# Hybrid decoder trunk on eight cores: planned free times for the shared buffers, and constant matmuls of 512 columns

### Which function is being tuned?

```python
def even_layer(h, ...):            # [A] short gated convolution || [B] RWKV-7 time mixing, 8 heads x 64
    proj = h @ w_in                # 1024 -> 4224
    ...
    y_a = a_b * conv_out * jax.nn.silu(a_z)
    ...
    def step(S, inp):              # wkv7_scan, over all tokens
        r_t, w_t, k_t, v_t, kk_t, a_t = inp
        sa = jnp.einsum('bhij,bhj->bhi', S, -kk_t)
        S = (S * w_t[:, :, None, :] + sa[..., None] * (kk_t * a_t)[:, :, None, :]
             + v_t[..., None] * k_t[:, :, None, :])
        return S, jnp.einsum('bhij,bhj->bhi', S, r_t)
    ...
    out = jnp.concatenate([y_a, y_b], axis=-1) @ w_out

def odd_layer(h, ...):             # [C] causal pooling || [D] chunked spatial gating, chunk 128
    proj = h @ w_in                # 1024 -> 2560
    ...
    mixed = jnp.einsum('gts,bnsgc->bntgc', w_s, vc) + spatial_b[:, :L].T[:, :, None]
    ...
    out = jnp.concatenate([y_c, y_d], axis=-1) @ w_out

def reference(...):
    for layer in range(DEPTH):
        hp, hs = rmsnorm(xp, norm_w[layer]), rmsnorm(xs, norm_w[layer])
        ...
        xp, xs = xp + op, xs + osm
```

### Which lines change?

Three parts. (1) Plan.step keeps the planned time at which each shared buffer comes free (FREES) and lets the engine that first writes it (TAKES) start no earlier. (2) All hand-over times become 0.1 us, and step vh is described as GpSimd's work after a delay. (3) Constant matmuls into the ring become 512 columns wide; a free ring bank is taken for them even while a chain is under way, and py gets the 128-column ones only where none is free. Their number is rounded to the nearest for a target of activity, in which a wide one counts 0.2133 for 0.22 us and a narrow one 0.055 for 0.08 us.

```diff
-    ... "vh": "V.59|G.57", ...
+    ... "vh": "V.59|D.35 G.57", ...
-HOPS = dict(P=0.2, A=0.13, V=0.15, G=0.15)
+HOPS = dict(P=0.1, A=0.1, V=0.1, G=0.1)
-KEEP, KEPT = 0.08, 0.055
+WIDE, NARROW, ROUND = (0.22, 0.2133, 1), (0.08, 0.055, 3), 0.5
+TAKES = {"nsq": ("A", "b"), "nmm": ("P", "ps"), "k2": ("A", "b0"), "j1": ("V", "b1"), "lora": ("AV", "qs"), "k1": ("AV", "qs"), "r1": ("AV", "qs"),
+         "v1": ("AV", "qs"), "cx": ("P", "px"), "sx2": ("P", "px"), "cy": ("P", "py"), "sx4": ("P", "py"), "vh": ("V", "Hp"), "a1": ("A", "g0"),
+         "a2": ("V", "g2"), "a3": ("A", "g1"), "e0": ("A", "g0"), "e1": ("A", "g1"), "e2": ("A", "g2"), "sx0": ("A", "g0"), "sx5": ("VG", "g1 g2")}
+FREES = {"nmm": ("P", "b"), "ks": ("P", "b0"), "jb": ("P", "b1"), "lora": ("V", "qs"), "kx": ("V", "qs"), "rx": ("V", "qs"), "vx_": ("V", "qs"),
+         "vh": ("VG", "px Hp"), "sx3": ("A", "px"), "e0": ("A", "py"), "nfin": ("V", "ps"), "a4": ("V", "g0 g1 g2"), "e5": ("V", "g0 g1 g2"),
+         "sx4": ("P", "g0"), "sxb": ("P", "g1 g2")}
...
     def step(self, k, since=0.0, small=False, **kw):
+        parts, held = TAKES.get(k, ("", ""))
+        held = max([since] + [self.freed.get(name, 0.0) for name in self.names(held, kw)])
+        if "P" in parts:
+            since = held
...
+                if x == "D":
+                    t += w
+                    continue
+                if x in parts:
+                    t = max(t, held)
...
+                done[x] = t
...
+        parts, frees = FREES.get(k, ("", ""))
+        for j, name in enumerate(self.names(frees, kw)):
+            self.freed[name] = done[parts[min(j, len(parts) - 1)]]
...
+    def names(self, text, kw):
+        return ["b%d" % (kw["kk"] % 2) if name == "b" else kw["ps"][0] if name == "ps" else name for name in text.split()]
...
     def keep(self, until):
...
-        n = min(int((BUSY - busy) / KEPT), int((until - at) / KEEP))
-        if n < 3:
-            return
-        if self.chaining:
-            bank = None
-        elif self.open_banks and self.left.get(self.open_banks[0], 0.0) <= at:
-            bank = (self.open_banks[0], self.turns.get(self.open_banks[0], -1) + 1)
+        if self.open_banks and self.left.get(self.open_banks[0], 0.0) <= at:
+            bank, (keep, kept, least) = (self.open_banks[0], self.turns.get(self.open_banks[0], -1) + 1), WIDE
+        elif self.chaining:
+            bank, (keep, kept, least) = None, NARROW
         else:
             return
+        n = min(int((BUSY - busy) / kept + ROUND), int((until - at) / keep))
+        if n < least:
+            return
         self.steps.append(dict(k="keep", i=len(self.steps), n=n, ps=bank, at=dict.fromkeys("AVG", at)))
-        self.at["P"] += n * KEEP
-        self.array.append((at, at + n * KEEP, KEPT / KEEP))
+        self.at["P"] += n * keep
+        self.array.append((at, at + n * keep, kept / keep))
...
-            out = M.ps[s["ps"][0]][:, 0:128] if s["ps"] else M.ps["py"].rearrange("p (q c t) -> p q c t", q=2, t=CH)[:, :, 3, :]
+            out = M.ps[s["ps"][0]] if s["ps"] else M.ps["py"].rearrange("p (q c t) -> p q c t", q=2, t=CH)[:, :, 3, :]
             for _ in range(s["n"]):
-                mm(out, lhsT=M.onesb, rhs=M.identb if s["ps"] else M.identb.rearrange("p (q t) -> p q t", q=2), start=True, stop=True)
+                mm(out, lhsT=M.onesb, rhs=M.cb[:, 0:512] if s["ps"] else M.identb.rearrange("p (q t) -> p q t", q=2), start=True, stop=True)
```

More of the change, by code:

```diff
@@ L321 @@
 SETS = dict([(k, LN_EXP) for k in ("nfin", "p4", "k3", "e4", "d3")] + [(k, SILU_TANH) for k in ("lorb", "pt", "e1", "a3", "m1", "vz")])
-HOPS = dict(P=0.2, A=0.13, V=0.15, G=0.15)
+HOPS = dict(P=0.1, A=0.1, V=0.1, G=0.1)
+TICK = 1.0
 DRAIN = 0.0
@@ L356, in __init__ @@
         self.ended = 0.0
+        self.freed = {}
         self.lock = None
@@ L404, in step @@
         kw["at"] = {}
+        done = {}
         for way in WAYS.get(k, ()):
@@ L517, in lay @@
             for x in P.at:
-                P.at[x] += 1.0
+                P.at[x] += TICK
             P.idle += 1
-            assert P.idle < 4000, len(live)
+            assert P.idle < 100000, len(live)
 def until(P, *tests):
```

### What does the profiler show before the change?

The page is one execution under the profiler, slowest core; times in us unless marked ns, Lnnn a source line. Parts: engine busy times, 40 slices in busy tenths (PEclk is TensorE's granted clock), DMA queues, the critical chain, the costliest instruction groups (busy, mean ns, idle before and its releaser), DMA issues.

```text
span 2249.0 us, 63954 instructions; the slowest of 8 cores (2237.9 to 2249.0 us)
## 1 busy us (share of the span) xinstructions
PE 1884.6 (84%) x23311; PEld 1135.2 (50%) x23311; DVE 1360.3 (60%) x2669; ACT 1249.2 (56%) x2591; POOL 367.1 (16%) x474
## 2 busy tenths in 40 slices
PE   3788777888888798899989888788788889889998
PEld 1355555656545554444444555565554465444444
DVE  1565566556666646767556566654655664586666
ACT  3665677645666635552346566664566564566223
POOL 0012222223212200000002222322212221000000
PEclk8999898888998899999999899987898999999999
DMA  8120000110101255441461100110010033444207
GB/s 186 48 39 2 16 3 17 32 39 30 21 2 21 40 167 154 112 103 22 144 155 20 21 2 2 25 38 31 29 30 2 2 58 124 134 130 120 49 17 231
DMA packets 66741, 135.88 MB, mean 60 GB/s; under 512 B 9728, under 2 KB 21248, under 8 KB 62848
## 3 DMA queue, kind: packets, MB, share of 16 engines
q1 hardware_dynamic: 60384, 94.80, 13.3%
q0 software_dynamic: 6048, 36.98, 9.6%
HBM read 126.69 MB, written 42.04 MB: 75 GB/s over the span
## 4 chain that ended last, share of the span: by engine, by line
PE 55%; DVE 15%; ACT 14%; issue 12%; DMA 2%; SPq 1%; DVEq 0%; ACTq 0%; POOL 0%; POOLq 0%
PE p L1136 33%; PE p L1158 3%; DVE hT L1744 3%; ACT L1438 3%; PE p L1395 2%; ACT work L1464 2%; PE p L1230 2%; PE p L1241 2%; PE p L1367 1%; PE py L1158 1%; ACT work L1454 1%; PE p L1249 1%; DVE work L2034 1%; ACT work L1566 1%; PE px L1284 1%
## 5 line engine op out<-in xcount | busy, mean ns | idle before, releaser
L1136 PE MATMUL p<-hT,ws 128*128 128x512 bf16 (+2 forms) x4176 | 815.0, 351 | 68.3 <-DVE hT L1744 22.4
L1136 PEld LDWEIGHTS p<-hT,ws 128*128 128x128 bf16 x4176 | 380.5, 102 | 427.0 <-issue 128.5
L1438 ACT ACT_TABLE_LOAD x189 | 242.5, 1283 | 4.5 <-PEq L2264 1.1
L1475 ACT ACTIVATE work<-work 128x512 bf16<-128x512 f32 (+1 forms) x200 | 106.2, 560 | 131.2 <-DVE work L1753 37.2
L1158 PE MATMUL p<-cb 128*128 128x128 bf16 x1884 | 156.0, 249 | 4.0 <-issue 1.3
L2142 POOL TENSOR_TENSOR Hp<-Hsum,eend 128x128 f32<-128x128 f32 x128 | 64.9, 507 | 535.7 <-DVE Hsum L1875 529.5
L1158 PEld LDWEIGHTS p<-cb 128*128 128x128 bf16 x1884 | 137.9, 113 | 19.3 <-issue 11.3
L1136 PE MATMUL p<-yTa,ws 128*128 128x512 bf16 (+1 forms) x640 | 145.8, 351 | 0.0
L1136 PE MATMUL p<-yTb,ws 128*128 128x512 bf16 (+1 forms) x640 | 145.4, 350 | 0.0
L1454 ACT ACTIVATE work<-p,prm 128x512 f32<-128x512 f32 (+1 forms) x130 | 81.6, 628 | 103.1 <-PE p L1136 66.5
L1557 ACT CAST work<-p 128x512 bf16<-128x512 f32 (+1 forms) x168 | 97.1, 581 | 65.3 <-PE p L1230 64.6
(11 more groups left out here) (192 smaller groups left out, 3614.2 us busy)
## 6 DMA issues: line engine op xcount, KB each, us to landing
xd<-work SPq DMA_DIRECT2D x96, 256.0 KB, 2.3
work<-xd SPq DMA_DIRECT2D x96, 256.0 KB, 6.9
work<-xT SPq DMA_DIRECT2D x64, 256.0 KB, 8.0
ws<-w_even POOLq DMA_DIRECT2D x14, 1024.0 KB, 9.6
ws<-w_odd POOLq DMA_DIRECT2D x14, 1024.0 KB, 10.3
yT<-work SPq DMA_DIRECT2D x32, 256.0 KB, 2.9
ws<-w_even POOLq DMA_DIRECT2D x8, 768.0 KB, 8.9
Hs<-swkv SPq DMA_DIRECT2D x8, 512.0 KB, 3.6
```

The source lines that it names most:

```text
L1136: ins = mm(M.ps[ps[0]][:, cols], lhsT=M.WS[slot[0]][:, w0 + k * 128:w0 + (k + 1) * 128], rhs=src(k, sl), start=k == 0, stop=k == 7)
L1438: e.add_instruction(mybir.InstLoadActFuncSet(name=M.nc.get_next_instruction_name(), engine=mybir.EngineType.Activation, act_func_set_id=fu ...
L1475: A(out=M.b[k % 2][:, 0:n], in_=M.xb[tb % 2][:, k, 0:n], func=AF.Square).then_inc(*B.on("act_norm", ("sq",) + s["b"]))
```

### What were the times without the change?

| | |
|---|---|
| time, median of 3 | 2333.54 us (2251.7 to 2393.03) |
| profiled execution, its own time | 2250.02 us |
| its span, slowest core | 2249.0 us (cores 2237.9 to 2249.0) |
| TensorE matmul busy | 1884.6 us, 84% |
| VectorE, ScalarE, GpSimd busy | 60%, 56%, 16% |
| mean granted TensorE clock of the cores | 0.923 to 0.928 |
| chain of work that ended last | PE 55%, DVE 15%, ACT 14%, issue 12%, DMA 2% |

### What was expected?

The prediction took the even layers as bound by interleaved dependent steps and by TensorE running partly at its lower level. Its terms, 15 + 18 + 5 - 3 = 35 us, led from 2,250 to 2,215 us, range 2,165 to 2,280 us.

### What happened to the run time?

New time over old: 0.9904, so faster.

The changed kernel takes 2,228.7 us; the ratio to the kernel before is 0.9904 (95% interval 0.9881 to 0.9928), against executions of before that lie at 2,248 to 2,252 us. It is faster by about 21 us, near 1%, clear of the measurement's uncertainty, and 13.7 us above the point that was predicted.

The account below looks back on a forecast made before the run.

Parts of the forecast that it names:

- Wide constant matmuls raise the clock of the even stages by 0.02 and give 15 us: Even stages, some 1,300 us: clock up about 0.02, about 28 us of TensorE time, about 15 us off the end.
- The same columns cost a third less, or the same gaps hold more: Constant matmuls: 512 columns cost about 0.2 us, a third less time, or the same gaps hold more columns.
- Knowing the free times removes the one wait of 18.2 us, or 18 us like it: TensorE's wait behind a VectorE shift into a shared buffer: planned free times let other work in, 18 us gained.
- The small waits of the chain shrink by 5 us: TensorE's waits on the chain's copies, 41 us in sum: a few us, say 5, gained by the new order.
- Shorter hand-overs cost 3 us: Planned hand-overs between engines: shorter ones call steps ready before they are, so 3 us is taken off the gain.
- The terms of 15 and 18 us: Gains forecast from the even stages' higher clock (15 us) and from filling the one long TensorE wait (18 us).
- The strongest way to the other side: Order worse by chance, chain's 41 us of waits double: about 2,300 us; chance 0.11 for slower by over 2%.

### Why was the prediction wrong in its terms and right in its direction?

Where TensorE's time went, as a mean of the six cores of each profile in which every matmul has its record (us; other work is busy time less the constant matmuls; the clock is the mean of all eight cores):

| kernel | span | constant matmuls | other work | idle | clock |
|---|---|---|---|---|---|
| before | 2,246 | 241 | 1,641 | 364 | 0.926 |
| wide matmuls, old order | 2,246 | 263 | 1,633 | 350 | 0.929 |
| narrow matmuls, new order | 2,219 | 245 | 1,621 | 352 | 0.935 |
| the whole change | 2,222 | 264 | 1,615 | 343 | 0.937 |
| no constant matmuls, new order | 2,239 | 0 | 1,741 | 498 | 0.877 |

The main cause of the outcome is the new order of the steps, and not the wide constant matmuls: with the new order and the old constant matmuls the kernel took 0.9866 of the time of before, with the old order and the new constant matmuls 1.0006. Nothing in the runs shows that this order is better by a rule. With the kernel before changed in one number only, the planned hand-over between engines, it took 0.992, 1.006, 1.017 and 0.991 of its time for 0.10, 0.105, 0.12 and 0.15 us. The orders that such edits make spread over 2.6% of the time, and the change is one of the better ones. What in those orders decides was not isolated: that part of the cause stays open. Of the changed order, the edit of step vh was not taken alone; with the hand-overs of 0.10 us and neither it nor the free times, the kernel before took the 0.992 just named. All three plans with hand-overs of 0.10 us (the changed one, the same without the free times, and that of before with this one edit) lie between 0.987 and 0.992; whether that is more than chance was not tested.

1. **Wide constant matmuls raise the clock of the even stages by 0.02 and give 15 us: wrong, the first step that failed.** The clock did rise, from 0.89 to 0.94 and from 0.86 to 0.90 in two such stretches of the slowest cores, but most of it came with the order: the mean clock went from 0.926 to 0.935 with the new order and the old constant matmuls, and to 0.937 with both. The wide matmuls alone moved the mean clock by 0.003 (0.926 to 0.929) and the time by nothing. The term was also priced too high. The prediction took 0.02 of the even stages' clock as 15 us, 7.5 us for each 0.01, by applying TensorE's share of the chain that ended last (55%) to all of its time there. Taking away all the constant matmuls cost 0.06 of the mean clock and only 16 us (13 by the ratios to the kernel before), 2.7 us for each 0.01, net of what they delay themselves. TensorE's other work stretched by 125 us in the table above, and its constant and idle time together shrank by 109 us, from 607 to 498. (The prediction counted some 1,300 us of even stages. On the profiled core of before the first even layer ends at 857 us and the second takes 826 us; the slip made the term smaller, not larger.)
2. **The same columns cost a third less, or the same gaps hold more: the price was wrong.** The prediction put a matmul of 512 columns at 0.2 us. It took 0.28 us (223 us for 791, tails and slow stretches included), against 0.33 us for four narrow ones of 83 ns: 15% less, and not a third. The prediction also allowed that the same gaps would hold more columns. That is what happened, 472,000 columns in place of 390,000, and the constants rose from 245 to 264 us. With the order fixed, 22 us more of constant matmuls removed 8 us of other work and 14 us of idle time: the sum is zero, and so was the effect. That balance could be asked of any such change: a hole filled is not a path shortened.
3. **Knowing the free times removes the one wait of 18.2 us, or 18 us like it: wrong, the second step that failed.** It is still 18.8 us after. The engine it is put down to, VectorE, was itself late for a load. Its row in the kernel before, and then its rows after, up to the copy that TensorE waits for:

```profile
34.91 0.49 DVE L1758 MEMSET work<- 128x520 f32 x1 [14.11 <-DMA sshift_s<-sshift]
```

```profile
36.21 0.49 DVE L1786 MEMSET work<- 128x520 f32 x1 [15.65 <-DMA sshift_s<-sshift]
...
37.28 5.35 DVE L1772 SCALAR_TENSOR_TENSOR hT<-work,prm,px 128x512 bf16<-128x512 f32 x8
42.56 0.14 DVE L1742 COPY work<-sc 128x1 f32<-128x1 f32 x1
```

   VectorE sat idle for 15.65 us for the DMA that loads sshift, then wrote the first normalised block, then made the copy. The free time of a buffer has no part in that: the wait is for a load at the start of the kernel, as VectorE's idle time of 14.11 us in the kernel before shows. Nor does the gain need the free times anywhere else: with them left out, which draws another order, and the rest of the change kept, the kernel took 0.990 of the time of before, against 0.9904 with them.
4. **The small waits of the chain shrink by 5 us: right in size.** TensorE's waits for the two copies of the scan's chain went from 41.2 to 35.6 us on the slowest cores, and by 8 us as a mean of all cores. That they took as much off the end is not shown.
5. **Shorter hand-overs cost 3 us: the wrong sign for this order, and the wrong kind of term.** With the old hand-overs put back into the changed kernel it took 1.018 of the time of before. But the ratios for 0.10, 0.105, 0.12 and 0.15 us named above show that such an edit has no steady sign: it draws another order.
6. **The sum and the other side.** The forecast was 35 us and the measured gain is 21 us. The terms of 15 and 18 us were not there, and what was there, an order that lets TensorE's other work run in 19 us less and wait 12 us less, was not in the sum but for the 5 us. That the time fell, as forecast, was luck by these runs: in the kernel before, hand-overs of 0.105 and 0.12 us sent it up by 0.6 and 1.7%. The strongest way to the other side, an order worse by chance at about 2,300 us, did not happen here, but it was real: hand-overs of 0.12 us gave 2,291 us, and the changed plan with the old hand-overs 2,295 us.

On the clock, the Trainium skill's page "TensorE: Matmul & The Clock Gate", Part 1, says that the default state is the throttled one and that activity releases it. By that rule the constant matmuls should hold the clock up, and the trace agrees: 0.877 without them and 0.937 with them. In time that came to 13 to 16 us of 2,245.

The whole change is a little slower than its order alone, 0.9904 against 0.9866. The two intervals overlap at their ends (from 0.9881 and up to 0.989), so that the wide matmuls cost a few us on top of the new order is likely, and not settled. By the table they hold 19 us more of TensorE there, for 6 us less of other work and 9 us less of idle time.

### What carries over to other kernels?

Where a host-side scheduler lays down the order of instructions, every edit of its inputs draws a new order. Before a gain of 1% is put down to what the edit means, run two or three neighbours of it that mean nothing (here 0.105 in place of 0.10 us); their spread is the error bar, and here it was wider than the gain. Work put into idle time to hold the clock up is to be priced by a run without it, not by the engine's share of the chain that ended last. And a long wait on an engine is followed one step further, to what that engine had been waiting for.

### What did the runs show that had not been expected?

- TensorE's clock and the time are loosely tied in this kernel: without constant matmuls the mean clock fell by 0.06 and the time rose by 0.6 to 0.7%.
- The granted clock follows the order of the work too, and more than the width of the filler: with narrow matmuls in both, the new order had 0.935 and the old 0.926, and with hand-overs of 0.105 and 0.12 us it was 0.918. Wide matmuls in the old order gave 0.929.
- Two plans that differ by 5 ns in one constant differ by 30 us in time, 2,235.8 against 2,265.3 us, each with its executions within 4 us of each other.
- The faster order gives ScalarE more to do. It has 205 table loads of 1.28 us in place of 189, 20 us more on that engine, and the kernel before with hand-overs of 0.10 us has 217 and is faster than before all the same. From the pages of before and after:

```profile
L1438 ACT ACT_TABLE_LOAD x189 | 242.5, 1283 | 4.5 <-PEq L2264 1.1
```

```profile
L1466 ACT ACT_TABLE_LOAD x205 | 263.0, 1283 | 4.7 <-PEq L2292 1.1
```
